# First chunk of the short convolution: token tiles 0 to 3 turned before the second and third weight splits, products of a whole half after them

## The chip, the cores and the metric

The kernel runs on one core of one Trainium2 chip. The metric is device time in microseconds of one execution of the whole kernel. A profiled execution gives a span, from the first to the last instruction, and its own time a little above it.

## The reference, cut to what matters

The model is a two-layer decoder trunk on 1024 tokens of width 1024. Layer 0 mixes with retention and sparse attention, layer 1 with a gated short convolution, and a mixture of experts follows each. The change lies at the start of layer 1's mixer:

```python
h = h + hierarchical_moe(xn, ...)          # layer 0's experts; the sum is done here, per token tile
xn = rms_norm(h, mix_norm_g[1])
def odd_mixer(xn, w_in, conv_w, conv_b, w_out):
    gate_b, gate_c, h = jnp.split(xn @ w_in, 3, axis=-1)
    u = gate_c * h
    y = causal_depthwise_conv(u, conv_w, width=3) + conv_b
    return (gate_b * y) @ w_out
```

## The kernel before, in words

The stage is `mix_and_conv` (L1720). Its tokens are 8 tiles of 128 rows (`NT` is 8). The product `xn @ w_in` is computed transposed: for a block i of 128 output columns (a chunk; there are 8), three weight blocks j = 0, 1, 2 (the parts C, h and B of `w_in`) are multiplied with all 1024 turned tokens, in two halves of 512 tokens. To keep float32 accuracy each operand is split in a high and a low part, and three products are summed over 8 slices k: 24 matmuls of 128x512 for one (i, j, half). So a chunk has 144 of them.

Before chunk 0 can be multiplied, each token tile t goes through this chain, which crosses three engines:

- VectorE `mix(t)` (L1845): residual row tile plus the two gated expert rows, two instructions.
- ScalarE `squares(t)` (L1789, L1791): squares with a row sum into the buffer `xn[t % 2]`, and the root. It waits for `mixed` and for `turned` of tile t - 2, whose buffer it overwrites.
- VectorE `invert(t)` (L1853): reciprocal of the root.
- ScalarE `scale_rows(t)` (L1795): the normed rows, into `xn[t % 2]`.
- TensorE `turn(t)` (L1917): 8 transposes into the one PSUM buffer `ps_t`. It waits for `normed` of t and for `x_low` of t - 1, since `ps_t` must have been read.
- ScalarE `take_turned(t)` (L1799): the high part from `ps_t`. VectorE `rest(t)` (L1858): the low part.

The weights of chunk 0 are split too: `high(0, j)` on ScalarE (L1807, 8 instructions) and `low(0, j)` on VectorE (L1864, 8 instructions). In the kernel before, `high(0, 1)` and `high(0, 2)` stand after the tiles 1 and 2 on ScalarE, `low(0, 1)` and `low(0, 2)` after `rest(1)` and `rest(2)` on VectorE. Each engine executes its own instructions in the order in which they are written, so this order by hand sets everything; waits are on semaphores.

TensorE's order before: tiles 0 to 4 are turned; then the 72 matmuls of the first half (tokens 0 to 511) run in six groups of 12, with `turn(5)`, `turn(6)` and `turn(7)` after the first, third and fifth group; then it waits for all eight low parts and runs the 72 matmuls of the second half. Then follow the chunks 1 to 7 in a loop, each with 144 matmuls. Chunk 1 waits for `low(1, 0)`, which on VectorE stands behind the convolution of chunk 0 (L1875 to L1880).

SyncE's queue stores the mixed rows tile by tile (L1759), waits for these stores and for `normed` of all eight tiles, and then loads the weights of chunk 1 and of later ones (L1780) where the rows had been.

Of the kernel before, what the change touches and what calls it, by code (L numbers as in the profile page):

```python
# [25 lines left out]
NT = S // P  # L26
KT = D // P
# [1692 lines left out]
def mix_and_conv(nc, name, ahead_rows, mix_ahead, gates, mix_out, cst, w, conv_w, conv_b, zT_hi, zT_lo, z_places, ahead, region):  # L1720

    PARTS, YA = mix_ahead.PARTS, mix_ahead.YA
    with Pool_(nc, name) as m:
        raw = region.conv_weights()
        xin, x_loaded = ahead_rows.rows, ahead_rows.loaded
# [26 lines left out]
        with nc.Block() as block:  # L1754
# [28 lines left out]
            @block.scalar  # L1783
            def _(act):
                def squares(t):
                    act.wait_ge(mixed, t + 1)
                    if t >= 2:
                        act.wait_ge(turned, t - 1)
                    act.activation(xn[:, t % 2, :], xin[:, t, :], ACT.Square, accum_out=ssq[:, t:t + 1]).then_inc(summed, 1)  # L1789
                    act.wait_ge(summed, t + 1)  # L1790
                    act.activation(root[:, t:t + 1], ssq[:, t:t + 1], ACT.Sqrt, bias=eps[:], scale=1.0 / D).then_inc(rooted, 1)  # L1791

                def scale_rows(t):
                    act.wait_ge(inverted, t + 1)
                    act.activation(xn[:, t % 2, :], xin[:, t, :], ACT.Copy, scale=rstd[:, t:t + 1]).then_inc(normed, 1)  # L1795

                def take_turned(t):
                    act.wait_ge(turned, t + 1)
                    act.activation(xT_hi[:, :, t * P:(t + 1) * P], ps_t[:], ACT.Copy).then_inc(x_high, 1)  # L1799

                def high(i, j):

                    act.wait_ge(raw_loaded[j], 16 * i + 16)
                    act.wait_ge(product[j], i)
                    here = raw_0 if isinstance(i, int) and i == 0 else raw
                    for k in range(KT):
                        last = act.activation(w_hi[:, j, k, :], here[:, j, k, :], ACT.Copy, scale=gains_T[:, k:k + 1])  # L1807
                    last.then_inc(hi_ready[j], 1)

                def body(i, first, more):  # L1810
                    if not first:
                        for j in (1, 2):
                            high(i, j)
                    act.wait_ge(product[0], i + 1)
                    act.wait_ge(u_ready, i)
                    act.activation(c_sb[:], ps[:, 0, :], ACT.Copy).then_inc(c_out, 1)
                    if more:
                        high(i + 1, 0)
                    act.wait_ge(z_ready, i + 1)
                    act.activation(zT_hi[:, ds(i, 1), :], z_sb[:].unsqueeze(1), ACT.Copy).then_inc(z_hi, 1)  # L1820

                act.wait_ge(eps_ready, 1)
                act.activation(root[:, 0:1], eps[:], ACT.Sqrt)
                act.wait_ge(mix_ahead.gain_loaded, 16)
                high(0, 0)
                for t in range(NT):
                    squares(t)
                    if t:
                        take_turned(t - 1)
                    scale_rows(t)  # L1830
                    if t in (1, 2):
                        high(0, t)
                take_turned(NT - 1)
                body(0, True, True)
                with act.Fori(1, KT - 1) as i:
                    body(i, False, True)
                body(KT - 1, False, False)

            @block.vector
            def _(dve):  # L1840
                def mix(t):
                    dve.wait_ge(x_loaded[t], 16)
                    dve.wait_ge(ya_loaded[t % YA], 32 * (t // YA + 1))
                    for c in range(2):
                        last = dve.scalar_tensor_tensor(xin[:, t, :], ya[:, t % YA, c, :], gates[:, t + c * NT:t + c * NT + 1],  # L1845
                                                        xin[:, t, :], ALU.mult, ALU.add)
                        if c == 0:
                            dve.drain()
                    last.then_inc(mixed, 1)

                def invert(t):
                    dve.wait_ge(rooted, t + 1)
                    dve.reciprocal(rstd[:, t:t + 1], root[:, t:t + 1]).then_inc(inverted, 1)  # L1853

                def rest(t):
                    at = slice(t * P, (t + 1) * P)
                    dve.wait_ge(x_high, t + 1)
                    dve.tensor_tensor(xT_lo[:, :, at], ps_t[:], xT_hi[:, :, at].bitcast(F32), ALU.subtract).then_inc(x_low, 1)  # L1858

                def low(i, j):  # L1860
                    dve.wait_ge(hi_ready[j], i + 1)
                    here = raw_0 if isinstance(i, int) and i == 0 else raw
                    for k in range(KT):
                        last = dve.scalar_tensor_tensor(w_lo[:, j, k, :], here[:, j, k, :], gains_T[:, k:k + 1],  # L1864
                                                        w_hi[:, j, k, :].bitcast(F32), ALU.mult, ALU.subtract)
                    last.then_inc(lo_ready[j], 1)

                def body(i, first, more):
                    if not first:
                        for j in (1, 2):  # L1870
                            low(i, j)

                    dve.wait_ge(c_out, i + 1)
                    dve.wait_ge(product[1], i + 1)
                    dve.tensor_tensor(u_sb[:, 2:S + 2], c_sb[:], ps[:, 1, :], ALU.mult).then_inc(u_ready, 1)  # L1875
                    dve.drain()
                    dve.tensor_scalar(y_sb[:], u_sb[:, 2:S + 2], taps[:, ds(i, 1), 2], bias[:, ds(i, 1)], ALU.mult, ALU.add)
                    dve.drain()
                    for j in (1, 0):
                        dve.scalar_tensor_tensor(y_sb[:], u_sb[:, j:S + j], taps[:, ds(i, 1), j], y_sb[:], ALU.mult, ALU.add)  # L1880
                        dve.drain()

                    if more:
                        low(i + 1, 0)
                    dve.wait_ge(product[2], i + 1)
                    dve.wait_ge(z_hi, i)
                    dve.tensor_tensor(z_sb[:], y_sb[:], ps[:, 2, :], ALU.mult).then_inc(z_ready, 1)
                    dve.wait_ge(z_hi, i + 1)
                    dve.tensor_tensor(zT_lo[:, ds(i, 1), :], z_sb[:].unsqueeze(1), zT_hi[:, ds(i, 1), :].bitcast(F32),
                                      ALU.subtract).then_inc(z_lo, 1)  # L1890

                dve.memset(eps[:], EPS).then_inc(eps_ready, 1)
                dve.memset(u_sb[:, 0:2], 0.0)
                mix(0)
                low(0, 0)
                for t in range(NT):
                    if t + 1 < NT:
                        mix(t + 1)
                    invert(t)
                    if t:  # L1900
                        rest(t - 1)
                    if t in (2, 3):
                        low(0, t - 1)
                rest(NT - 1)
                dve.wait_ge(taps_loaded, 64)
                body(0, True, True)
                with dve.Fori(1, KT - 1) as i:
                    body(i, False, True)
                body(KT - 1, False, False)

            @block.tensor
            def _(pe):
                def turn(t):
                    pe.wait_ge(normed, t + 1)
                    pe.wait_ge(x_low, t)
                    for k in range(KT):
                        last = pe.transpose(ps_t[:, k, :], xn[:, t % 2, k * P:(k + 1) * P], cst.ident[:])  # L1917
                    last.then_inc(turned, 1)
# [10 lines left out]
                    if half == 1:  # L1929
                        last.then_inc(product[j], 1)  # L1930

                first, second = range(KT // 2), range(KT // 2, KT)
                for t in range(5):
                    turn(t)
                multiply(0, 0, 0, first)
                turn(5)
                multiply(0, 0, 0, second)
                multiply(0, 1, 0, first)
                turn(6)
                multiply(0, 1, 0, second)  # L1940
                multiply(0, 2, 0, first)
                turn(7)
                multiply(0, 2, 0, second)
                pe.wait_ge(x_low, NT)
                for j in range(3):
                    multiply(0, j, 1)
# [1088 lines left out]
```

## Time and profile before

| | us |
|---|---|
| median of 3 runs | 1938.13 (1936.12 to 1938.7) |
| profiled execution, its own time | 1937.61 |
| its span | 1936.0 |
| TensorE busy | 1760.8 (91%) |
| VectorE busy | 1195.7 (62%) |
| ScalarE busy | 923.4 (48%) |
| first turn in the stage of the convolution | at 1136.87 |
| first product of it | at 1160.25 |
| last product of it | ends 1428.44 |

Times in the rows are microseconds from the start of the span. PE is TensorE's matmul, PEld its weight load, DVE is VectorE, ACT ScalarE, SP the sync engine's queue. PEclk is the TensorE clock that was granted, as a share of 2.4 GHz: 0.50 is the low level of 1.2 GHz, 1.00 the full one. A group's mean duration is longer than the distance from one matmul to the next, since they are pipelined.

### The profile page before, as it was taken

What the parts mean: (1) busy time and instruction counts of PE and PEld (TensorE: products, weight loads), DVE (VectorE), ACT (ScalarE), POOL (GpSimd) and SP (SyncE); (2) the same over time, 40 slices, a digit from 0 to 9 for tenths busy, and PEclk for the clock granted to TensorE, in tenths of its full rate; (3) what the DMA queues carried; (4) which work ended last, traced back from release to release, by engine and by line L of the source; (5) the groups of instructions that cost most, each with busy time, mean ns of one, the idle gap of its engine ahead of it and who ended that gap; (6) DMA issues with size and microseconds to landing.
All of it is one profiled execution on the core that took longest, in us unless ns stands there. A gap on an engine that the chain in (4) does not pass through costs nothing. (4 is left out here: it accounts for less than half of the span.)

```text
span 1936.0 us, 29504 instructions
## 1 busy us (share of the span) xinstructions
PE 1760.8 (91%) x11387; PEld 1406.8 (73%) x11388; DVE 1195.7 (62%) x1766; ACT 923.4 (48%) x1164; POOL 329.2 (17%) x267
## 2 busy tenths in 40 slices
PE   8999999778999999799999929999999969999990
PEld 6888888756667787578787727888877748888770
DVE  3323554466666455699998864343435559999884
ACT  5212332333444422488888753232312148888870
POOL 0000000021000011244443200000000124344420
PEclk9999999899999999799999959999999979999995
DMA  5433334702000353889999772111224289999976
GB/s 194 154 120 125 117 110 128 154 11 78 2 2 2 107 185 117 312 345 374 376 371 371 299 261 76 44 46 52 76 96 175 99 335 354 374 383 374 370 275 270
DMA packets 145840, 373.36 MB, mean 193 GB/s; under 512 B 41014, under 2 KB 75966, under 8 KB 120974
## 3 DMA queue, kind: packets, MB, share of 16 engines
q1 hardware_dynamic: 114134, 308.34, 43.7%
q0 software_dynamic: 22368, 45.47, 6.6%
q10 hardware_dynamic: 9216, 17.93, 2.5%
q8 instruction: 77, 1.26, 0.3%
q14 instruction: 45, 0.37, 0.1%
HBM read 330.11 MB, written 75.10 MB: 209 GB/s over the span
## 5 line engine op out<-in xcount | busy, mean ns | idle before, releaser
L1530 PE MATMUL ex_ps_h<-odd_split 128*128 128x512 f32 x768 | 195.1, 405 | 6.9 <-DVE odd_split L1659 6.8
L1530 PE MATMUL ex_ps_h<-even_split 128*128 128x512 f32 x768 | 194.6, 404 | 7.4 <-DVE even_split L1659 7.3
L1530 PEld LDWEIGHTS ex_ps_h<-even_split 128*128 128x128 f32 x768 | 141.5, 191 | 46.2 <-DVE even_split L1659 12.7
L1530 PEld LDWEIGHTS ex_ps_h<-odd_split 128*128 128x128 f32 x768 | 141.8, 191 | 45.6 <-DVE odd_split L1659 13.3
L588 PE MATMUL in_ps<-in_w_hi,in_xT_hi 128*128 128x512 f32 (+1 forms) x440 | 170.3, 387 | 0.8 <-DVE in_xT_lo L466 0.8
L588 PE MATMUL in_ps<-in_w_lo,in_xT_hi 128*128 128x512 f32 (+1 forms) x440 | 167.0, 379 | 0.0
L588 PE MATMUL in_ps<-in_w_hi,in_xT_lo 128*128 128x512 f32 (+1 forms) x440 | 165.4, 376 | 0.0
L1927 PE MATMUL conv_ps<-conv_xT_hi,conv_w_hi 128*128 128x512 f32 x384 | 150.7, 392 | 1.9 <-DVE conv_w_lo L1864 1.9
L1927 PE MATMUL conv_ps<-conv_xT_hi,conv_w_lo 128*128 128x512 f32 x384 | 150.1, 391 | 0.0
L1927 PE MATMUL conv_ps<-conv_xT_lo,conv_w_hi 128*128 128x512 f32 x384 | 150.1, 391 | 0.0
L475 DVE TENSOR_SCALAR in_stage<-in_ps,in_rstd 128x512 f32<-128x512 f32 (+1 forms) x56 | 40.0, 715 | 156.5 <-PE in_ps L588 156.5
L2732 ACT ACTIVATE att_prob<-att_ps_s 128x512 f32<-128x512 f32 x114 | 66.8, 595 | 120.5 <-PE att_ps_s L2659 119.2
L588 PEld LDWEIGHTS in_ps<-in_w_hi,in_xT_hi 128*128 128x128 f32 x440 | 82.7, 188 | 17.5 <-DVE in_xT_lo L466 1.3
L588 PEld LDWEIGHTS in_ps<-in_w_hi,in_xT_lo 128*128 128x128 f32 x440 | 82.8, 188 | 17.2
L588 PEld LDWEIGHTS in_ps<-in_w_lo,in_xT_hi 128*128 128x128 f32 x440 | 82.5, 188 | 14.4
L2760 DVE TENSOR_REDUCE att_low<-att_ps_m 128x2 f32<-128x768 f32 (+7 forms) x80 | 72.0, 914 | 26.5 <-PE att_ps_m L2624 24.1
L1927 PEld LDWEIGHTS conv_ps<-conv_xT_hi,conv_w_hi 128*128 128x128 f32 x384 | 72.7, 189 | 17.3 <-DVE conv_w_lo L1864 2.3
L1551 PE MATMUL ex_ps_y<-even_split,ex_h_hi 128*128 128x512 f32 x256 | 83.6, 408 | 1.6 <-DVE ex_h_lo L1673 1.6
L1126 PE MATMUL out_ps_o<-even_split,even_x_hi 128*128 128x512 f32 x256 | 82.7, 405 | 2.5 <-DVE even_x_lo L1056 2.5
L1551 PE MATMUL ex_ps_y<-odd_split,ex_h_hi 128*128 128x512 f32 x256 | 83.4, 407 | 1.6 <-DVE ex_h_lo L1673 1.6
L1927 PEld LDWEIGHTS conv_ps<-conv_xT_hi,conv_w_lo 128*128 128x128 f32 x384 | 72.5, 189 | 15.3
L1927 PEld LDWEIGHTS conv_ps<-conv_xT_lo,conv_w_hi 128*128 128x128 f32 x384 | 72.5, 189 | 14.9
(375 smaller groups left out, 3945.4 us busy)
## 6 DMA issues: line engine op xcount, KB each, us to landing
all_region<-in_moe_w_gate SPq DMA_DIRECT2D x16, 1024.0 KB
all_region<-in_moe_w_up SPq DMA_DIRECT2D x16, 1024.0 KB
all_region<-in_moe_w_down SPq DMA_DIRECT2D x16, 1024.0 KB, 13.5
experts_w_gu<-in_moe_w_gate SPq DMA_DIRECT2D x16, 1024.0 KB
experts_w_gu<-in_moe_w_up SPq DMA_DIRECT2D x16, 1024.0 KB
experts_w_d<-in_moe_w_down SPq DMA_DIRECT2D x16, 1024.0 KB
slot_rows<-slots SPq DMA_DIRECT2D x32, 512.0 KB, 5.2
all_region<-in_ev_w_in SPq DMA_DIRECT2D x12, 1024.0 KB
```

Of the source, the lines that this page charges most:

```text
L475: dve.tensor_scalar(stage[:, q % 4, 0:n], ps[:, q % BANKS, 0:n], rstd[:, t:t + 1], None, ALU.mult).then_inc(staged, 1)
L588: last = pe.matmul(ps[:, q % BANKS, 0:n], a[:, k, at], w_part[:, b % 2, k, 0:n], start=(k == 0 and j == 0), stop=(k == KT - 1 and j == 2))
L1126: last = pe.matmul(ps_o[:, t % 2, cols], a[:, k, :], w_part[:, b, k, :], start=(k == 0 and j == 0), stop=(k == KT - 1 and j == 2))
L1530: last = pe.matmul(ps_h[:, u % 2, :], a[:, u % 2, k, :], w[:, k, :], start=(k == 0 and j == 0), stop=(k == KT - 1 and j == 2))
L1551: last = pe.matmul(ps_y[:, at], a[:, u % 2, k, :], w[:, k, at], start=(k == 0 and j == 0), stop=(k == DE // P - 1 and j == 2))
L1927: last = pe.matmul(ps[:, j, at], w_part[:, j, k, :], x_part[:, k, at], start=(k == 0 and q == 0), stop=(k == KT - 1 and q == 2))
L2732: act.activation(prob[:, c % 4, :], ps_s[:, c % 2, :], ACT.Exp).then_inc(exped, 1)
L2760: dve.tensor_reduce(low[:, n % 2, b, hs[0]:hs[-1] + 1], src, X, ALU.max, negate=True).then_inc(reduced, 1)
```

## The change

Half of the token tiles (0 to 3) are normed and turned ahead of the second and third weight splits. TensorE turns tiles 0 to 3, waits for their low parts, and multiplies the first half in groups of 24, with `turn(4)`, `turn(5)` and `turn(6)` after the three groups and `turn(7)` directly after `turn(6)`. On ScalarE `take_turned(t)` of the tiles 4 to 7 moves behind `scale_rows(t)` of the same tile; before it stood behind `squares(t + 1)`.

```diff
+    FIRST_TILES = NT // 2
...  scalar
-                for t in range(NT):
+                for t in range(FIRST_TILES):
                     squares(t)
                     if t:
                         take_turned(t - 1)
                     scale_rows(t)
-                    if t in (1, 2):
-                        high(0, t)
-                take_turned(NT - 1)
+                take_turned(FIRST_TILES - 1)
+                high(0, 1)
+                for t in range(FIRST_TILES, NT):
+                    squares(t)
+                    scale_rows(t)
+                    if t == FIRST_TILES:
+                        high(0, 2)
+                    take_turned(t)
...  vector
-                for t in range(NT):
-                    if t + 1 < NT:
+                for t in range(FIRST_TILES):
+                    if t + 1 < FIRST_TILES:
                         mix(t + 1)
                     invert(t)
                     if t:
                         rest(t - 1)
-                    if t in (2, 3):
-                        low(0, t - 1)
-                rest(NT - 1)
+                rest(FIRST_TILES - 1)
+                mix(FIRST_TILES)
+                for t in range(FIRST_TILES, NT):
+                    invert(t)
+                    if t < FIRST_TILES + 2:
+                        low(0, t - FIRST_TILES + 1)
+                    if t + 1 < NT:
+                        mix(t + 1)
+                    rest(t)
...  tensor
-                first, second = range(KT // 2), range(KT // 2, KT)
-                for t in range(5):
+                for t in range(FIRST_TILES):
                     turn(t)
-                multiply(0, 0, 0, first)
-                turn(5)
-                multiply(0, 0, 0, second)
-                multiply(0, 1, 0, first)
-                turn(6)
-                multiply(0, 1, 0, second)
-                multiply(0, 2, 0, first)
-                turn(7)
-                multiply(0, 2, 0, second)
+                pe.wait_ge(x_low, FIRST_TILES)
+                for j in range(3):
+                    multiply(0, j, 0)
+                    turn(FIRST_TILES + j)
+                turn(NT - 1)
                 pe.wait_ge(x_low, NT)
```

The number of instructions of each kind stays as it was; SyncE's and GpSimd's code is not touched.

## Rows read from the trace of the kernel before

**Rows 1.** The page: busy time, share of the span, instructions.
```profile
PE 1760.8 (91%) x11387; PEld 1406.8 (73%) x11388; DVE 1195.7 (62%) x1766; ACT 923.4 (48%) x1164; POOL 329.2 (17%) x267
```

**Rows 2.** Engines in stretches: stretch, length, busy (instructions), clock, DMA share, GB/s.
```profile
1137.00:1160.00 23.00, 9.03 (x39) 7.51 (x40) 19.40 (x33) 19.40 (x39) 0.00 (x0) 0.50 0.82 272
1160.00:1180.00 20.00, 20.00 (x94) 16.68 (x93) 7.76 (x10) 9.87 (x13) 0.00 (x0) 0.89 0.34 110
...
1300.00:1428.00 128.00, 128.00 (x566) 106.02 (x565) 51.09 (x111) 33.37 (x96) 0.00 (x0) 1.00 0.16 49
1600.00:1880.00 280.00, 277.38 (x1332) 222.19 (x1331) 252.41 (x174) 237.91 (x204) 107.42 (x56) 1.00 0.93 363
```

**Rows 3.** Instructions in order of time, TensorE: start, duration, what [idle before].
```profile
1141.51 1.97 PE L1917 MATMUL conv_ps_t<-all_ident,odd_zT_lo_again 128*128 128x128 f32 x8 [2.67 <-DVE conv_xT_lo L1858]
...
1158.66 1.94 PE L1917 MATMUL conv_ps_t<-all_ident,odd_zT_lo_again 128*128 128x128 f32 x8 [3.92 <-ACT odd_zT_lo_again L1795]
1160.25 0.78 PE L1927 MATMUL conv_ps<-conv_xT_hi,conv_w_hi 128*128 128x512 f32 x1
...
1164.23 0.40 PE L1927 MATMUL conv_ps<-conv_xT_hi,conv_w_hi 128*128 128x512 f32 x1
...
1164.93 1.04 PE L1917 MATMUL conv_ps_t<-all_ident,odd_zT_lo_again 128*128 128x128 f32 x8
...
1171.28 1.03 PE L1917 MATMUL conv_ps_t<-all_ident,odd_zT_lo_again 128*128 128x128 f32 x8
...
1177.63 1.03 PE L1917 MATMUL conv_ps_t<-all_ident,odd_zT_lo_again 128*128 128x128 f32 x8
...
1181.26 0.39 PE L1927 MATMUL conv_ps<-conv_xT_hi,conv_w_hi 128*128 128x512 f32 x1
...
1199.65 0.50 PE L1927 MATMUL conv_ps<-conv_xT_hi,conv_w_hi 128*128 128x512 f32 x1 [1.88 <-DVE conv_w_lo L1864]
```

**Rows 4.** The same, ScalarE.
```profile
1140.84 2.44 ACT L1807 ACTIVATE conv_w_hi<-slot_rows,all_mix_gains_T 128x128 fp32r<-128x128 f32 x8
...
1151.57 1.15 ACT L1795 ACTIVATE odd_zT_lo_again<-all_region,conv_rstd 128x1024 f32<-128x1024 f32 x1 [0.37 <-DVE conv_rstd L1853]
...
1166.01 1.03 ACT L1799 ACTIVATE conv_xT_hi<-conv_ps_t 128x1024 fp32r<-128x1024 f32 x1 [1.95 <-PE conv_ps_t L1917]
1166.93 1.14 ACT L1795 ACTIVATE odd_zT_lo_again<-all_region,conv_rstd 128x1024 f32<-128x1024 f32 x1
1167.97 1.05 ACT L1789 ACTIVATE odd_zT_lo_again<-all_region 128x1024 f32<-128x1024 f32 x1
...
1169.14 0.29 ACT L1791 ACTIVATE conv_root<-conv_ssq,conv_eps 128x1 f32<-128x1 f32 x1
```

**Rows 5.** The same, VectorE.
```profile
1141.07 2.63 DVE L1845 SCALAR_TENSOR_TENSOR all_region<-slot_rows,all_gates,all_region 128x1024 f32<-128x1024 f32 x2
...
1151.38 0.16 DVE L1853 RECIPROCAL conv_rstd<-conv_root 128x1 f32<-128x1 f32 x1
...
1152.57 2.18 DVE L1864 SCALAR_TENSOR_TENSOR conv_w_lo<-slot_rows,all_mix_gains_T,conv_w_hi 128x128 fp32r<-128x128 f32 x8
...
1167.07 1.22 DVE L1858 TENSOR_TENSOR conv_xT_lo<-conv_ps_t,conv_xT_hi 128x1024 fp32r<-128x1024 f32 x1 [1.53 <-ACT conv_xT_hi L1799]
```

**Rows 6.** Stretches as in Rows 2, at idle gaps of TensorE and behind them.
```profile
806.40:808.50 2.10, 0.02 (x1) 0.06 (x1) 2.10 (x3) 2.07 (x2) 0.00 (x0) 1.00 0.99 400
809.30:812.60 3.30, 3.30 (x9) 2.57 (x8) 3.30 (x2) 0.00 (x0) 0.00 (x0) 0.50 0.69 214
...
1197.70:1199.70 2.00, 0.12 (x2) 0.05 (x1) 2.00 (x9) 0.00 (x0) 0.00 (x0) 1.00 0.00 0
...
1428.40:1432.40 4.00, 0.07 (x2) 0.06 (x1) 2.44 (x2) 1.11 (x2) 0.07 (x1) 0.76 0.00 0
1432.40:1437.30 4.90, 4.90 (x12) 3.84 (x13) 3.07 (x3) 3.65 (x2) 1.88 (x8) 0.50 0.79 256
```

**Rows 7.** Line 1780 (weight loads): issue to landing.
```profile
DMA to landing us min/median/max: 3.7/3.8/7.5
```

## The prediction

> **What bounds the kernel now.** I read the page's busy times first: TensorE is busy 91% of the span [rows 1], so the question is where it idles and where its clock is low. The stretches give that by stage. From 1137 to 1160 us TensorE is busy 9.0 of 23 us at clock 0.50, while ScalarE and VectorE are busy 19.4 us each: the turning of the first token tiles is bound by the chain over three engines, not by TensorE. From 1160 on TensorE has no gap; from 1300 to 1428 it is busy for the whole stretch at full clock [rows 2]. The order of time shows the seams: the fifth turn at 1158.66, the first product at 1160.25, the turns of the tiles 5, 6 and 7 at 1164.93, 1171.28 and 1177.63 between products without idle time, the second half from 1181.26, and one wait of 1.88 us before chunk 1, for `low(1, 0)` [rows 3]. So the time at which the second half starts (1181.26) sets everything behind it, and I work that out for the new order. Behind it nothing starts by a clock of its own: the weight loads wait for splits, and the experts' stage has TensorE busy 277.4 of 280 us at full clock with the DMA at 0.93 [rows 2]. I let a shift pass through whole.
>
> **The front part: a gain.** `high(0, 1)` (2.44 us) [rows 4] and `low(0, 1)`, `low(0, 2)` (2.18 us each), and `mix(4)` (2.63 us) [rows 5] leave the way of tiles 2 and 3, and the fifth turn is no longer ahead of the products. Up to `turn(1)` at 1141.51 nothing changes. From there what is left of a tile's chain is: turn 1.97 us at the low clock, 0.04 to the high part, 1.03, 0.03 to the low part, 1.22, and 0.15 to the next turn, 4.4 us [rows 3 to 5]. The other branch (squares, root, reciprocal, scaling) runs beside it: the root of tile 3 is ready near 1147.0 and its scaling, behind the high part of tile 2, ends near 1150.0, before the low part of tile 2 (1150.2). So `turn(2)` starts near 1145.95, `turn(3)` near 1150.35, its low part ends near 1154.65, and the first product starts near 1154.9 instead of 1160.25 [rows 3]: **-5.35 us**. Bounds: -6.0 with no 0.15 between steps, -4.5 if each of the three steps takes 0.3 more.
>
> **The middle: covered.** At full clock 24 products and a turn take 1177.63 - 1171.28 = 6.35 us; a turn and 12 products take 1181.26 - 1177.63 = 3.63, so 12 products are 2.72 and a turn among products is 0.91. The first 12 products take 1164.93 - 1160.25 = 4.68, since the clock goes from low to full only 4.0 us after the first of them: 1.96 more than 2.72 [rows 3]. With the same rise, the new order has `turn(4)` at 1154.9 + 4.68 + 2.72 = 1162.3, `turn(5)` at 1168.65, `turn(6)` at 1175.0. Queued against that:
> - VectorE: `mix(4)` 1154.55 to 1157.2, reciprocal of tile 4 at 1158.7 (after squares and root, 1.46 us), `low(0, 1)` until 1161.0, needed at 1163.2: slack 2.2. `mix(5)` until 1163.6, low part of tile 4 until 1165.7, `low(0, 2)` until 1168.1, needed at 1169.5: slack 1.4. `mix(6)` until 1170.6, low part of tile 5 until 1172.0, `mix(7)` 1172.25 to 1174.9.
> - ScalarE: `high(0, 1)` 1153.3 to 1155.7, squares of tile 4 at 1157.2 behind `mix(4)`, `high(0, 2)` until 1162.4, high part of tile 4 from 1163.4, squares of tile 5, scaling until 1167.1 (needed 1168.65: slack 1.5), scaling of tile 6 until 1173.5 (needed 1175.0: slack 1.5).
> So these moves cost nothing, hidden by 24 products each. If that cover is gone they cost what they slip beyond 1.4 us; the fewest are 0, the most I take is one `mix`, 2.6 us.
>
> **The end of the first half: a loss.** Now `turn(7)` follows `turn(6)` directly, and it needs `normed` of tile 7. On ScalarE `squares(7)` stands behind `take_turned(6)`, which waits for `turn(6)`. No product is left to run in between, since the second half waits for all low parts. From the start of `turn(6)`: turn 1.04, 0.05, then 0.92 of the high part before squares may start (the distance of 1166.01 and 1166.93), 1.46 from squares to the end of the root (1167.97 to 1169.43), 0.05, reciprocal and its signal 0.19 (1151.38 to 1151.57), scaling 1.15, 0.08 [rows 3 to 5]: `turn(7)` starts 4.94 after `turn(6)`, a gap of **3.90 us**. Then the turn 1.04, and from its end the high part (0.04 + 1.03), the low part (0.03 + 1.22) and 0.15: a gap of **2.47 us**, which before lay under 12 products. `mix(7)` is ready at 1174.9 against squares at 1177.0 and adds nothing.
>
> The sum from the first product to the second half: before 1181.26 - 1160.25 = 21.0 us, with three turns of 0.91. Now four turns, two at 0.91 and two bare at 1.04, and both gaps: 21.0 + (1.82 + 2.08 - 2.73) + 3.90 + 2.47 = 28.55. The second half would start at 1154.9 + 28.55 = 1183.45, **+2.2 us** against 1181.26.
>
> **The clock: a second loss.** What does an idle gap do to the granted clock? At 806.4 TensorE idles 2.08 us at clock 1.00; in the stretch 809.3 to 812.6, in the middle of dense matmuls, the clock is 0.50. At 1428.4 it idles 3.93 us, and from 1432.4 to 1437.3 matmuls run at 0.50. After the 1.88 us before 1199.65 it stays at 1.00 [rows 6, 3]. Here two gaps, 3.90 and 2.47, stand with only 1.04 us of transposes between them, so I expect the low level (1.2 GHz) when the second half starts. `turn(7)` itself then takes 1.97 instead of 1.04, if the drop has come by then: 0 to 0.93, I take half, 0.5. The low stretch in running products was 3.3 us at least (809.3), 4.0 (1160.25 to 1164.23) and 4.9 (1432.4 to 1437.3) [rows 3, 6]; 4.0 us of it cost 1.96, so 3.0 to 6.0 us cost 1.5 to 2.9, and I take 4.5 us: 2.2. Together **+2.7 us**.
>
> The Trainium skill ("TensorE: Matmul & The Clock Gate", section "Why this matters for your kernels") advises no idle gaps over about 3 us between bursts of matmuls. By that rule the first gap alone would bring the low clock and the second alone would not; the trace is stricter, with a drop behind 2.08 us. The rule makes the same sum as the rows as long as the first gap comes out above 3 us.
>
> **What is late next.** `sp.wait_ge(normed, NT)` is met near 1179.8 instead of 1174.4, so the weights of chunk 1 are issued some 5.3 us later, near 1180.2. They land within 7.5 us of issue [rows 7], by 1187.7 at the latest; `high(1, 0)` asks for them after the copy of C, near 1189.5. Hidden, by 2 us; were it not, a microsecond or two would be added ahead of `low(1, 0)`. The store of the last tile (`mix(7)` at 1174.9 instead of 1165.4) ends before 1180. The wait of 1.88 us before chunk 1 hangs on `product[1]` of the second half and stays.
>
> **Sum.** -5.35 + 7.55 + 2.7 = +4.9 us. The profiled execution took 1937.6, so 1942.5; its time lies 0.5 below the median of the runs, 1938.1, which would give 1943.0. I predict 1942.8 us.
>
> **The rivals.**
> - The clock holds over both gaps, or the gap ahead of `turn(7)` is under 2 us. Then only +2.2: about 1940.1. For it: the clock stayed over 1.88 us [rows 6]. Against it: 3.90 and 2.47 are longer, and what stands between them is short. 11%.
> - The middle is not covered: `low(0, 2)` or the scaling of tile 5 or 6 comes later than the products before it end, since the slack is 1.4 us and several waits are chained. It costs up to 2.6 more: about 1944.8. For it: ScalarE and VectorE are the busier engines here [rows 2]. Against it: every single slack is positive. 9%.
> - The delay is taken up behind the convolution, by a stage whose transfers don't wait for it: about 1938.2. For it: DMA 0.93 in the experts' stage. Against it: TensorE leaves only 2.6 of 280 us idle there [rows 2], so there is next to nothing to take it up. 6%.
> - Other side, not slower: turns at 4.4 us distance instead of 5.8 and the short bursts around the gaps are enough for the clock. Then the clock is full from `turn(2)` on: 2 x 0.93 for two turns and 1.96 for the first products, 3.8 us gained, and nothing is lost at the gaps: -5.35 - 3.8 + 7.55 = -1.6, about 1936.5. It decides where a turn of 2 us in every 4.4 counts as activity enough. For it: the share of busy time in the turns goes from 34% to 45%. Against it: over 1137 to 1160, with 9.0 of 23 us busy, the clock never rose [rows 2]. 4%.
>
> My forecast has 70%, and its own range is 1940.8 to 1945.2 (the low clock at both ends, the front part at both ends).
>
> **How the numbers follow.** The range is 1938.9 to 1946.2: it takes in the rival of the held clock and that of the uncovered middle, and leaves out the last two. What a measurement of this kernel tells from no change is about 0.2%, 3.9 us, so the line to "slower" is near 1942.0. Most of the forecast's own case and of the uncovered middle lie above it, some 0.60 in all; the lower part of it, the held clock and the absorbed delay lie within, 0.35; beyond -3.9 us there is the mechanism of the other side with a faster front, 0.05.
>
> **What would show it.** In the changed trace: the first product near 1154.9 and the turns 4.4 us apart; `turn(7)` with some 3.9 us idle before it, whose releaser is the scaling on ScalarE; the next product with some 2.5 us idle before it, released by the low part; clock 0.50 for 3 to 6 us from there; the second half's start near 1183.5 to 1184.4; products of the middle without idle time; the same 1.9 us before chunk 1; and the end of the last product some 4.9 us later. The prediction is wrong if the first product comes before 1153 or after 1156.5, if a gap stands before `turn(5)` or `turn(6)`, or if the delay at the last product isn't found again at the end.

## The result, and the profile after

| | before | changed |
|---|---|---|
| median of 15 runs each, us | 1938.13 (1931.54 to 1940.82) | 1942.72 (1938.88 to 1952.24) |
| ratio, 95% interval | | 1.0026 (1.0017 to 1.0036) |
| profiled execution, its own time, us | 1937.61 | 1940.31 |

The changed kernel is slower by 0.26% (4.6 us by the medians, 3.3 to 7.0 us by the interval of the ratio). A second set of runs on another occasion gave 1.0035 (1.0019 to 1.0052). The profiled execution lies 2.4 us below its median, and the trace says why: the convolution's stage began at 1124.75 us instead of 1127.02, by small differences far ahead of it. So I count inside the stage from here on. The first turn comes 9.85 us after the stage's first VectorE instruction in both profiles; times below are from the first turn.

TensorE in order of time, changed kernel (start, duration, what, idle before it and its releaser); they answer to [rows 3]:

```profile
1134.60 1.97 PE L1929 MATMUL conv_ps_t<-all_ident,odd_zT_lo_again 128*128 128x128 f32 x8 [21.71 <-ACT odd_zT_lo_again L1796]
1139.23 1.97 PE L1929 MATMUL conv_ps_t<-all_ident,odd_zT_lo_again 128*128 128x128 f32 x8 [2.67 <-DVE conv_xT_lo L1864]
...
1148.06 1.94 PE L1929 MATMUL conv_ps_t<-all_ident,odd_zT_lo_again 128*128 128x128 f32 x8 [2.46 <-DVE conv_xT_lo L1864]
1152.37 0.80 PE L1939 MATMUL conv_ps<-conv_xT_hi,conv_w_hi 128*128 128x512 f32 x1 [2.37 <-DVE conv_xT_lo L1864]
...
1159.37 1.03 PE L1929 MATMUL conv_ps_t<-all_ident,odd_zT_lo_again 128*128 128x128 f32 x8
...
1165.71 1.03 PE L1929 MATMUL conv_ps_t<-all_ident,odd_zT_lo_again 128*128 128x128 f32 x8
...
1172.06 1.03 PE L1929 MATMUL conv_ps_t<-all_ident,odd_zT_lo_again 128*128 128x128 f32 x8
1176.94 1.97 PE L1929 MATMUL conv_ps_t<-all_ident,odd_zT_lo_again 128*128 128x128 f32 x8 [3.85 <-ACT odd_zT_lo_again L1796]
1181.28 0.79 PE L1939 MATMUL conv_ps<-conv_xT_hi,conv_w_hi 128*128 128x512 f32 x1 [2.37 <-DVE conv_xT_lo L1864]
...
1202.05 0.50 PE L1939 MATMUL conv_ps<-conv_xT_hi,conv_w_hi 128*128 128x512 f32 x1 [1.89 <-DVE conv_w_lo L1870]
```

The gain and the loss stand in one column. The first product comes 17.8 us after the first turn instead of 23.4. The turns of tiles 4, 5 and 6 have no idle time before them. Then come the two gaps, 3.85 and 2.37 us, with one slow turn (1.97 us) between. The second half starts at 46.7 instead of 44.4, and chunk 1 at 67.5 instead of 62.8.

ScalarE in the first gap, changed kernel; they answer to [rows 4]:

```profile
1173.13 1.02 ACT L1800 ACTIVATE conv_xT_hi<-conv_ps_t 128x1024 fp32r<-128x1024 f32 x1 [2.56 <-PE conv_ps_t L1929]
1174.05 1.05 ACT L1790 ACTIVATE odd_zT_lo_again<-all_region 128x1024 f32<-128x1024 f32 x1
...
1175.22 0.29 ACT L1792 ACTIVATE conv_root<-conv_ssq,conv_eps 128x1 f32<-128x1 f32 x1
1175.74 1.15 ACT L1796 ACTIVATE odd_zT_lo_again<-all_region,conv_rstd 128x1024 f32<-128x1024 f32 x1 [0.23 <-DVE conv_rstd L1859]
```

Between the end of `turn(6)` and the start of `turn(7)` ScalarE does the high part of tile 6, the squares, the root and the scaling of tile 7, one after another.

Stretches of the changed kernel (columns as in Rows 2); they answer to [rows 2, 6]:

```profile
1134.60:1152.30 17.70, 7.81 (x32) 6.26 (x32) 9.05 (x11) 12.38 (x21) 0.00 (x0) 0.50 0.86 266
1155.50:1173.00 17.50, 17.50 (x90) 14.59 (x88) 14.57 (x27) 11.38 (x22) 0.00 (x0) 1.00 0.24 96
1173.10:1176.90 3.80, 0.00 (x0) 0.00 (x0) 1.39 (x2) 3.50 (x5) 0.00 (x0) 0.87 0.28 109
1181.30:1186.10 4.80, 4.80 (x11) 3.78 (x12) 0.00 (x0) 0.00 (x0) 0.00 (x0) 0.50 0.66 158
1186.20:1200.00 13.80, 13.80 (x62) 11.21 (x60) 4.81 (x5) 3.36 (x9) 0.00 (x0) 1.00 0.00 0
1203.30:1206.50 3.20, 3.20 (x9) 2.42 (x8) 1.22 (x1) 3.20 (x10) 0.00 (x0) 0.50 0.57 165
1604.00:1884.00 280.00, 277.32 (x1330) 221.88 (x1330) 253.09 (x174) 237.54 (x202) 107.50 (x56) 1.00 0.93 363
```

The clock falls in the first gap (0.87 is the mean over it), stays at 0.50 (1.2 GHz) for the first 4.8 us of the second half, and goes to 1.00 (2.4 GHz). From the second half's start to chunk 1 it takes 20.8 us instead of 18.4: 2.4 us for the low clock. The sixth line is one that I had not counted on: behind the wait of 1.89 us ahead of chunk 1 the clock is low again. From the start of chunk 1 to the end of the last product it takes 230.4 us instead of 228.8, so the last product ends 6.2 us later after the first turn than before. The experts' stage is as it was.

### The profile page after: what moved, and what is told of

The parts are those of the page before. It is cut to its first block and busy times, and to the rows that moved or that the text cites. A ratio compares the mean times of both kernels' runs of the same rounds, so it can differ in the third digit from the quotient of the medians.

```text
span 1938.6 us, 29505 instructions
## 1 busy us (share of the span) xinstructions
PE 1761.9 (91%) x11388; PEld 1406.4 (73%) x11388; DVE 1197.4 (62%) x1766; ACT 923.5 (48%) x1164; POOL 330.0 (17%) x267
## 6 DMA issues: line engine op xcount, KB each, us to landing
experts_w_d<-in_moe_w_down SPq DMA_DIRECT2D x16, 1024.0 KB, 15.8
```

## The experiments

All were timed against the kernel before in five rounds. The last columns are from one profile each: idle time ahead of `turn(7)` and ahead of the second half, and the time from the stage's first VectorE instruction to the first product of chunk 1. This last measure does not depend on what happened ahead of the stage, and it counts a first turn that comes late.

| kernel | ratio (95%) | gap 1, us | gap 2, us | stage to chunk 1, us | against before, us |
|---|---|---|---|---|---|
| before | 1 | none | none | 72.6 | |
| changed | 1.0026 (1.0017 to 1.0036) | 3.85 | 2.37 | 77.3 | +4.7 |
| changed again | 1.0035 (1.0019 to 1.0052) | 3.86 | 2.37 | 77.2 | +4.5 |
| gaps filled | 1.0009 (0.9995 to 1.0023) | 0.2 | none | 75.5 | +2.9 |
| gap alone | 1.0021 (1.0009 to 1.0033) | none | 2.37 | 76.4 | +3.8 |
| squares first | 1.0017 (1.0003 to 1.0032) | 2.68 | 2.37 | 76.7 | +4.0 |
| spread | 1.0007 (0.9992 to 1.0023) | 1.08 | none | 73.0 | +0.3 |
| ahead | 0.9991 (0.9976 to 1.0005) | 1.43 | none | 70.9 | -1.7 |
| before, long fillers | 1.0005 (0.9991 to 1.0018) | none | none | 76.1 | +3.5 |
| ahead, long fillers | 1.0004 (0.9987 to 1.0020) | 1.46 | none | 75.4 | +2.8 |
| tight | 0.9986 (0.9975 to 0.9997) | none | none | 68.2 | -4.5 |
| tight, fillers | 0.9970 (0.9957 to 0.9982) | none | none | 66.4 | -6.3 |
| tight, held | 0.9969 (0.9955 to 0.9983) | none | none | 66.1 | -6.5 |

**Gaps filled.** What costs the time, the waiting in the gaps or the clock behind them? `warm_up(..., n)` issues n matmuls whose product nobody reads (fillers); a line of L115 in a profile is one of them.

```diff
                 for j in range(3):
                     multiply(0, j, 0)
                     turn(FIRST_TILES + j)
+                warm_up(pe, ps[:, 2, COLS:2 * COLS], w_hi[:, 2, 0, :], xT_hi[:, 0, 0:COLS], 16)
                 turn(NT - 1)
+                warm_up(pe, ps[:, 2, COLS:2 * COLS], w_hi[:, 2, 0, :], xT_hi[:, 0, 0:COLS], 10)
                 pe.wait_ge(x_low, NT)
```

> The changed kernel with 16 filler matmuls of 128x512 (3.6 us at full clock) in the gap before turn(7) and 10 (2.3 us) in the gap before the second half; they write a PSUM bank that the second half overwrites, and change nothing that is computed. My theory (of the +4.9 us forecast, 2.7 are the low clock after two gaps): turn(7) starts where it did, the clock stays 1.00, turn(7) takes 1.04 instead of 1.97 us, the second half starts 45.7 us after the first turn instead of 46.7 and its first products run at full clock, chunk 0 ends 62.3 us after the first turn instead of 65.6; the kernel is 3 us faster than the changed one, +2 us (+0.10%) over the one before. Rival (the clock is not what costs; the loss is all waiting): no shorter than the changed kernel, +0.26%.

Gaps filled, TensorE in order of time at the tail, and then stretches of it:

```profile
1182.47 3.90 PE L115 MATMUL conv_ps<-conv_xT_hi,conv_w_hi 128*128 128x512 f32 x16
1186.58 1.09 PE L1929 MATMUL conv_ps_t<-all_ident,odd_zT_lo_again 128*128 128x128 f32 x8 [0.20 <-ACT odd_zT_lo_again L1796]
1187.43 2.57 PE L115 MATMUL conv_ps<-conv_xT_hi,conv_w_hi 128*128 128x512 f32 x10
1190.05 0.50 PE L1939 MATMUL conv_ps<-conv_xT_hi,conv_w_hi 128*128 128x512 f32 x1
```

```profile
1181.70:1190.00 8.30, 8.09 (x43) 6.31 (x41) 2.61 (x3) 4.53 (x6) 0.00 (x0) 1.00 0.36 122
1190.10:1206.00 15.90, 15.90 (x70) 13.17 (x71) 4.36 (x4) 3.36 (x9) 0.00 (x0) 1.00 0.27 66
1160.70:1166.50 5.80, 5.80 (x14) 4.56 (x15) 4.18 (x10) 4.03 (x10) 0.00 (x0) 0.50 0.46 184
```

The turn still starts 4.90 us after `turn(6)` (4.88 in the changed kernel): the wait is the same, filled or not. But it takes 1.09 us instead of 1.97, the clock is 1.00 throughout, and from the second half's start to chunk 1 it takes 18.5 us instead of 20.8. So filling the gaps recovers 0.9 + 2.3 = 3.2 us. The stage measure shows only 1.8 of it, because in this profile the low clock at the start of the products lasted 5.9 us instead of 3.0 and cost 1.3 us more. The chunk did not end at 62.3 as expected but at 63.8 for that reason. The ratio fell from 1.0026 to 1.0009, as it should; but the two intervals overlap, so the timing alone does not prove it, and the 3.2 us rest on the rows of one profile each; against the second profile of the changed kernel it would be 2.0.

**Gap alone.** The kernel before, with `turn(7)` behind the last group:

```diff
                 multiply(0, 1, 0, second)
-                multiply(0, 2, 0, first)
+                multiply(0, 2, 0)
                 turn(7)
-                multiply(0, 2, 0, second)
```

> The kernel before with one thing altered: turn(7) stands behind all products of the first half instead of ahead of the last 12, so only the gap of the low part before the second half is there (2.4 us), and no gap before turn(7). My theory, by the rows of before (a drop behind 2.1 us of idle time): second half 46.9 us after the first turn (44.4 before), low clock for 3 to 5 us behind it in most executions, chunk 0 ends 65.2 us after the first turn (60.9 before), +4.3 us (+0.22%). Rival, by the rule that only gaps over about 3 us bring the low clock: clock 1.00 throughout, chunk 0 ends at 63.4, +2.5 us (+0.13%).

Gap alone, stretches: the gap, what follows it, and then the rest of the second half:

```profile
1181.30:1183.60 2.30, 0.00 (x0) 0.00 (x0) 1.23 (x1) 1.02 (x1) 0.00 (x0) 1.00 0.14 32
1184.20:1187.50 3.30, 3.30 (x9) 2.54 (x8) 0.00 (x0) 0.00 (x0) 0.00 (x0) 0.50 0.00 0
1187.60:1201.00 13.40, 13.40 (x60) 11.07 (x59) 4.16 (x4) 3.36 (x9) 0.00 (x0) 1.00 0.00 0
```

Behind a single gap of 2.37 us, with 17 us of dense matmuls at full clock ahead of it, the clock was low. From the second half's start to chunk 1 it took 20.1 us instead of 18.4. The stage is 3.8 us longer and the kernel 0.21% slower. The Trainium skill ("TensorE: Matmul & The Clock Gate", section "Why this matters for your kernels") advises no idle gaps over about 3 us between bursts of matmuls; this trace shows that a shorter one, 2.37 us, can bring the low clock too. It is one profile, and the timing alone would not tell: without the low clock 0.13% was expected, and the interval begins at 0.09%.

**Squares first.** The changed kernel; the squares of tile 7 leave the first gap:

```diff
                 for t in range(FIRST_TILES, NT):
-                    squares(t)
+                    if t < NT - 1:
+                        squares(t)
                     scale_rows(t)
...
+                    if t == NT - 2:
+                        squares(NT - 1)
                     take_turned(t)
...
+                    if t == NT - 2:
+                        invert(NT - 1)
                     rest(t)
```

> The changed kernel with squares(7) ahead of take_turned(6) on ScalarE and invert(7) ahead of rest(6) on VectorE; TensorE's order as changed. My theory (the first gap is the chain high part, squares, root, scaling): squares leave the gap, and what bounds turn(7) is the low part of tile 6: gap ahead of turn(7) 2.5 us instead of 3.85, gap behind it 2.4 as before; both are under 3 us but the clock still goes low, as it did behind the single gap of 2.37 us; first product of chunk 1 some 66.1 us after the first turn (67.5 changed, 62.8 before), +0.18% against before. Rival (two gaps under 3 us leave the clock at 1.00): 63.7 us, +0.05%.

Squares first, TensorE at the tail, and a stretch from the fall of the clock on:

```profile
1178.94 1.06 PE L1935 MATMUL conv_ps_t<-all_ident,odd_zT_lo_again 128*128 128x128 f32 x8 [2.68 <-DVE conv_xT_lo L1867]
1182.38 0.79 PE L1945 MATMUL conv_ps<-conv_xT_hi,conv_w_hi 128*128 128x512 f32 x1 [2.37 <-DVE conv_xT_lo L1867]
```

```profile
1176.30:1178.90 2.60, 0.00 (x0) 0.00 (x0) 1.39 (x2) 2.24 (x4) 0.00 (x0) 1.00 0.36 143
1180.60:1187.40 6.80, 5.02 (x12) 3.96 (x13) 1.23 (x1) 0.47 (x1) 0.00 (x0) 0.50 0.88 226
```

The first gap shrinks from 3.85 to 2.68 us, and its releaser is now the low part on VectorE instead of the scaling on ScalarE. So the squares of tile 7 were part of the longer gap, as the prediction had it. The clock still fell, but only behind `turn(7)`, which took 1.06 us; the second half took 20.8 us to chunk 1, as in the changed kernel. In this profile two gaps under 3 us (2.68 and 2.37) brought the low clock as the pair of 3.85 and 2.37 did.

**Spread, ahead.** The changed kernel with TensorE's order 24 products, `turn(4)`, then 12, `turn(5)`, 12, `turn(6)`, 12, `turn(7)`, 12:

```diff
-                for j in range(3):
-                    multiply(0, j, 0)
-                    turn(FIRST_TILES + j)
-                turn(NT - 1)
+                multiply(0, 0, 0)
+                turn(4)
+                multiply(0, 1, 0, first)
+                turn(5)
+                multiply(0, 1, 0, second)
+                turn(6)
+                multiply(0, 2, 0, first)
+                turn(7)
+                multiply(0, 2, 0, second)
```

> The changed kernel with only TensorE's order altered: 24 products, turn(4), 12, turn(5), 12, turn(6), 12, turn(7), 12. My theory (the tail is the chain high part, squares, root, scaling behind take_turned, 3.9 us after each turn): each turn now waits, some 1.2 us of idle time before turns 5, 6 and 7, turns 4.9 us apart; the second half starts 43 to 44 us after the first turn (44.4 in the kernel before, 46.7 changed). No low clock, since no idle time is over 1.5 us: -1 us (-0.05%) against before; with a low clock +1 us. Rival (VectorE's and ScalarE's work is the bound in the middle, not the order): turns over 5.5 us apart, second half after 45.5 us or later, +0.1% or more.

Spread, TensorE in order of time, the turns 5, 6 and 7:

```profile
1164.88 1.09 PE L1929 MATMUL conv_ps_t<-all_ident,odd_zT_lo_again 128*128 128x128 f32 x8 [1.11 <-ACT odd_zT_lo_again L1796]
1171.23 1.09 PE L1929 MATMUL conv_ps_t<-all_ident,odd_zT_lo_again 128*128 128x128 f32 x8 [2.51 <-ACT odd_zT_lo_again L1796]
1176.18 1.09 PE L1929 MATMUL conv_ps_t<-all_ident,odd_zT_lo_again 128*128 128x128 f32 x8 [1.08 <-ACT odd_zT_lo_again L1796]
```

Two of the three turns wait 1.1 us, as expected; `turn(6)` waits 2.51, since on VectorE `low(0, 2)` stands ahead of `mix(6)`, and the squares of tile 6 wait for that. I had missed it: the result is +0.3 us in the stage, between theory and rival. By the rows most of the loss of the changed order is gone with TensorE's order alone; the timing (1.0007, 0.9992 to 1.0023) fits that, but overlaps the changed kernel's.

The ahead kernel has this order too, and on ScalarE the squares of tiles 5 and 6 stand ahead of the high part of the tile before. VectorE's order behind `rest(3)` becomes `mix(4)`, `mix(5)`, `invert(4)`, `low(0, 1)`, `mix(6)`, `invert(5)`, `rest(4)`, `low(0, 2)`, `invert(6)`, `rest(5)`, `mix(7)`, `rest(6)`, `invert(7)`, `rest(7)`.

```diff
-                    squares(t)
-                    scale_rows(t)
-                    if t == FIRST_TILES:
-                        high(0, 2)
-                    take_turned(t)
+                squares(4)
+                scale_rows(4)
+                high(0, 2)
+                for t in (5, 6):
+                    squares(t)
+                    take_turned(t - 1)
+                    scale_rows(t)
+                take_turned(6)
+                squares(7)
+                scale_rows(7)
+                take_turned(7)
```

> As the spread kernel, and the order on ScalarE and VectorE altered as well: squares(5) and squares(6) ahead of the high part of the tile before, mix one tile earlier. My theory: the front part's gain of 5.4 us is kept but for 2.3 us (mix(7) ends late, so turn(7) waits some 1.6 us): second half 41.4 us after the first turn, chunk 0 ends at about 58, -3 us (-0.16%) against before and 7 to 8 us faster than the changed kernel. Rival (the front part brings nothing that isn't given back, whatever the tail): second half at 44 us or later, 0.0% or more.

It came out at -1.7 us in the stage, and the timing (0.9991, to 1.0005) does not separate it from no change. The low clock at the first products lasted 5.5 us in its profile, 1.5 us longer than I had counted. `turn(7)` waited 1.43 us, near the 1.6 expected. The rival (44 us or later to the second half) does not fit this profile: 42.7.

**Tight.** VectorE and ScalarE have idle time in the front part of the changed kernel. The tight kernel uses it, with TensorE's order of the spread kernel:

```diff
+                high(0, 1)
                 take_turned(FIRST_TILES - 1)
-                high(0, 1)
...
+                mix(4)
                 rest(3)
-                mix(4)
```

Behind these, VectorE goes on with `low(0, 1)`, `invert(4)`, `mix(5)`, `mix(6)`, `invert(5)`, `low(0, 2)`, `rest(4)`, `invert(6)`, `mix(7)`, `rest(5)`, `invert(7)`, `rest(6)`, `rest(7)`; ScalarE with squares and scaling of tile 4, `high(0, 2)`, squares and scaling of tile 5, `take_turned(4)`, and so on, squares and scaling of each tile ahead of the high part of the tile before.

> The spread order on TensorE (turns 4 to 7 with 12 products between them), and VectorE's and ScalarE's idle time in the front part used: mix(4) ahead of rest(3), high(0, 1) ahead of take_turned(3); behind it mix(5), mix(6) and mix(7) and their squares as early as they can be. My theory (in the ahead kernel the late mix(7) costs 1.4 us and the low part of tile 4 costs 0.4): no idle time of TensorE from the first product to the second half; second half some 40 us after the first turn if the low clock ends 4 us into the products (44.4 before, 46.7 changed), first product of chunk 1 at 58.5 to 59.5, -3.5 us (-0.18%) against before. Rival (mix(4) in the front part delays rest(3), or VectorE stays the bound): no better than the ahead kernel, 61 us.

Tight, TensorE in order of time, from the first product to chunk 1:

```profile
1157.11 0.79 PE L1952 MATMUL conv_ps<-conv_xT_hi,conv_w_hi 128*128 128x512 f32 x1 [2.37 <-DVE conv_xT_lo L1871]
1164.30 1.03 PE L1942 MATMUL conv_ps_t<-all_ident,odd_zT_lo_again 128*128 128x128 f32 x8
1167.92 1.04 PE L1942 MATMUL conv_ps_t<-all_ident,odd_zT_lo_again 128*128 128x128 f32 x8
1171.90 1.06 PE L1942 MATMUL conv_ps_t<-all_ident,odd_zT_lo_again 128*128 128x128 f32 x8 [0.19 <-DVE conv_xT_lo L1871]
1175.83 1.06 PE L1942 MATMUL conv_ps_t<-all_ident,odd_zT_lo_again 128*128 128x128 f32 x8
...
1197.88 0.62 PE L1952 MATMUL conv_ps<-conv_xT_hi,conv_w_hi 128*128 128x512 f32 x1 [1.88 <-DVE conv_w_lo L1877]
```

The first product is as early as in the changed kernel (17.6 us after the first turn), and the longest idle time up to the second half is 0.19 us; the second half starts at 39.9 and chunk 1 at 58.3. The stage is 4.5 us shorter than before. The timing says -0.14% (-0.25 to -0.03%), -2.7 us. So the front part's gain is real and can be kept; it was the tail that gave it back.

**Fillers.** In the front part the clock is 0.50, and each turn takes 1.94 to 1.97 us. Can it be raised there? The first fillers, 56 ahead of the first turn and 16 behind each of the turns 0 to 3 (16 to 26 in the kernel before), multiply the identity with itself:

```diff
+                warm_up(pe, ps[:, 2, COLS:COLS + P], cst.ident[:], cst.ident[:], 56)
                 for t in range(FIRST_TILES):
                     turn(t)
+                    warm_up(pe, ps[:, 2, COLS:COLS + P], cst.ident[:], cst.ident[:], 16)
```

> The ahead kernel with filler matmuls (identity by identity, 128x128) in the idle time of the front part: 56 before the first turn and 16 behind each of the turns 0 to 3. They write a PSUM bank that later work overwrites. My theory (clock 0.50 from the first turn on is a cost of its own): if the clock goes to 1.00 before the first turn, turns take 1.04 instead of 1.97 us each (3.7 us less up to the first product: 14 us after the first turn instead of 17.8), and the first 12 products 2.7 instead of 4.7 us (2 us less); first product of chunk 1 about 56 us after the first turn instead of 61.1, -5 us on the ahead kernel, -0.3 to -0.4% against before. Rivals: identity fillers don't raise the clock (then as the ahead kernel, -0.1%); or ScalarE and VectorE bind at once, and only the 2 us of the products come: -0.2%.

> The kernel before, with the same fillers in the idle time of its front part (56, then 16, 22, 26 and 26 between the turns), nothing else altered. My theory (there the chain of splits and mixes on ScalarE and VectorE binds, since two of the turns wait for the scaling): turns are only partly nearer to each other, 1 to 2 us gained, and the first products at full clock give 2 us: first product of chunk 1 at 59 us after the first turn instead of 62.8, -0.15 to -0.2%. If the clock is not raised: 62.8, 0.0%. If the low clock of the turns bound it wholly: 57, -0.3%.

Ahead, long fillers, TensorE in order of time (the first turn and the fillers around it) and a stretch with three of the turns' fillers in it:

```profile
1128.54 15.55 PE L115 MATMUL conv_ps<-all_ident 128*128 128x128 f32 x112 [11.97 <-PEq L78]
1143.93 1.04 PE L1940 MATMUL conv_ps_t<-all_ident,odd_zT_lo_again 128*128 128x128 f32 x8
1144.80 3.74 PE L115 MATMUL conv_ps<-all_ident 128*128 128x128 f32 x32
```

```profile
1150.00:1160.00 10.00, 10.00 (x92) 10.00 (x92) 3.21 (x4) 6.56 (x11) 0.00 (x0) 1.00 0.87 232
```

Both missed their numbers mainly for one reason: each such filler is two matmuls in the trace (56 of them are x112, 16 are x32), some 0.11 us apart at full clock, so it takes 0.22 us and not 0.11. TensorE never idled, and the fillers themselves held the turns up: the first by 5.5 us in the ahead kernel and 4.3 us in the kernel before, and the later ones by up to 0.9 us each. The clock did go to 1.00 and turns took 1.04 us. With 5.5 us of delay in it, the ahead kernel with fillers still was within noise of before. The next two kernels use about half the number:

> The tight kernel with fillers again (identity by identity), sized by their measured 0.22 to 0.24 us each at full clock: 26 before the first turn and 9 behind each of the turns 0 to 3. My theory (the earlier fillers, 56 and 16, were twice too long and delayed the first turn by 6 us and each later one by 0.9): the first turn comes no later, turns are 3.5 us apart instead of 4.4, the first 12 products take 2.7 us: first product of chunk 1 some 54 to 55 us after the first turn, -8 us (-0.4%) against before. Rival (ScalarE and VectorE bind once TensorE is faster): 57 us or more after the first turn, -0.25%; other rival (fillers that end in time don't keep the clock): as the tight kernel.

Tight with 26 and 9 fillers, TensorE in order of time, and its stretches around the first turn:

```profile
1136.26 1.27 PE L1942 MATMUL conv_ps_t<-all_ident,odd_zT_lo_again 128*128 128x128 f32 x8 [2.01 <-ACT odd_zT_lo_again L1796]
...
1144.33 1.06 PE L1942 MATMUL conv_ps_t<-all_ident,odd_zT_lo_again 128*128 128x128 f32 x8 [0.46 <-DVE conv_xT_lo L1871]
...
1147.86 1.06 PE L1942 MATMUL conv_ps_t<-all_ident,odd_zT_lo_again 128*128 128x128 f32 x8 [0.46 <-DVE conv_xT_lo L1871]
...
1162.83 1.06 PE L1942 MATMUL conv_ps_t<-all_ident,odd_zT_lo_again 128*128 128x128 f32 x8 [1.43 <-DVE conv_xT_lo L1871]
```

```profile
1126.00:1130.10 4.10, 3.72 (x17) 3.75 (x18) 2.66 (x4) 3.75 (x11) 0.00 (x0) 0.50 0.93 344
1137.10:1140.40 3.30, 3.30 (x18) 3.30 (x17) 2.41 (x4) 3.27 (x6) 0.00 (x0) 0.50 1.02 397
1140.50:1192.00 51.50, 46.65 (x259) 39.04 (x257) 31.18 (x49) 28.67 (x56) 0.00 (x0) 1.00 0.46 143
```

From the second on, the turns of the front part are 3.5 us apart, and the kernel is faster than the one before by 0.30% (0.18 to 0.43%). Chunk 1 begins 56.5 us after the first turn, not at 54 to 55: `turn(5)` now waits 1.43 us for the low part of tile 4, as the rival has it, and behind the 2.01 us of idle time ahead of the first turn the clock was low for 3.3 us.

> The tight kernel with fillers, with 33 instead of 26 ahead of the first turn (there 2.0 us of idle time were left, and the clock went low again for 3.4 us in the first turn), and 7 more (1.6 us) in the 1.88 us wait ahead of chunk 1, behind which the clock went low for 3.4 us in the profiles of five of eleven other kernels. My theory (that low stretch costs 1.6 us each time, in about half of the executions): first turn at 1.04 us, first product of chunk 1 some 55.5 us after the first turn instead of 56.5, last product 1.6 us less behind it where the low stretch would have come: 1 to 2 us faster than with 26 fillers, -0.35 to -0.4% against before. Rival (more fillers delay the first turn, as the 56 did): -0.25% or less.

The clock now stayed at 1.00 from the first turn to the last product in its profile, but 33 were 0.5 us too many: the first turn came 10.3 us after the stage's start. Chunk 1 began 55.8 us after it. The ratio, 0.9969 (0.9955 to 0.9983), is that of 26 fillers; the extra gain of 1 to 2 us is not shown.

> The changed kernel again, beside the tight kernels on one chip: +4 to +5 us (+0.21 to +0.26%) against before; in its profile one low stretch across the second half's start and, if it comes again, a second one behind the 1.9 us wait ahead of chunk 1.

The changed kernel again came at +0.35% (0.19 to 0.52%), above the expectation, which lies within the interval. Its profile has both low stretches.

## Why the prediction was right

Point by point, times from the first turn in the profile of the changed kernel:

- The front part: first product predicted at 18.0, measured 17.8; the gain is 5.6 us instead of 5.35. The chain of turn, high part and low part at 4.4 us a tile was right to 0.05 us between turns (4.43 and 4.40); the last step, from `turn(3)` to the first product, took 4.31 where 4.55 was taken.
- The middle: covered, as said. The slack of `low(0, 2)` and of the scalings was enough; TensorE idled at none of the turns 4 to 6. The spread kernel shows how near it was: with half of the products between turns, each of the turns 5 to 7 waits.
- The tail: gaps 3.90 and 2.47 predicted, 3.85 and 2.37 measured, with the releasers that were named. The squares-first kernel bears out the composition of the first.
- The clock: 2.7 us predicted, 0.93 for the turn and 2.4 for the second half measured, 3.3 together. Gaps filled recovers 3.2 by its rows. The half that I took for the turn was a guess between two outcomes; the profile happened to have the upper one. The second profile of the changed kernel has 1.72 us for that turn and 19.9 us from the second half's start to chunk 1: 0.7 and 1.5, together 2.2. So the 2.7 lies between the two, and the price scatters by a microsecond.
- The weight loads of chunk 1 and the wait ahead of it: hidden, and 1.89 us, as said.
- Sum: +4.9 predicted, +4.7 to chunk 1 measured, +4.6 in the medians. From the first turn to the end of the last product it is +6.2 and +6.1 in the two profiles of the changed kernel, not +4.9.

That the numbers agree so closely is in part luck. The interval of the ratio is 3.7 us wide. Two things were not in the sum: the low stretch behind the wait ahead of chunk 1 (1.6 us when it comes), and the scatter of the low clock at the first products, 3.0 to 6.0 us in these profiles (3.0 us in the changed kernel's first profile, against 4.0 in the rows of before, gave 0.4 us back; in its second profile the low clock there lasted some 5.6 us and took 0.8 us). One sign that the prediction had named can't be checked from single profiles: whether the delay at the last product is found again at the end. Behind the last product the kernel before took 507.6 us, the changed kernel 506.2 in one profile and 509.2 in the other. The low stretch behind that wait is in 5 of the 12 profiles that have the wait (changed twice, gap alone, squares first, tight) and not in 7, the kernel before among them. I can't tell from so few whether the changed orders make it more frequent; a part of the +4.6 may be this.

The rivals: the held clock did not happen in either profile of the changed kernel, the absorbed delay is refuted by the medians, the uncovered middle by the trace. The fourth rival, that turns at 4.4 us distance raise the clock by themselves, did not happen, but its price was of the right kind: with fillers that do raise it, the front part is 2 us shorter (the first product 15.8 us after the first turn instead of 17.8) and the products at full clock gain more.

## What to carry to other kernels

When a step is moved forward in a pipeline over several engines, work out the last element's chain as carefully as the first's: here 5.6 us were won where the products start, and lost again because the last turns had no products left to lie under. Keep some of the long engine's work behind the last short step, and sum each engine's own queue up to that point before choosing the order; the tight order wins from the same front part. Price an idle gap of TensorE of 2 us or more at more than its length: here 6.2 us of gaps cost another 3.3 us at the low clock behind them, and 2.2 us in a second profile. Take that as a chance and not as a certainty, as the next section shows.

## What the runs showed of the hardware

- How long a gap is does not decide alone whether the clock falls. Around 655 us, in a stage that no edit touches, each of the 13 profiles has the same idle gap of 2.46 us. Behind it the clock was 0.50 for some 3 us in 5 of them (before, gaps filled, squares first, tight with fillers, tight held) and stayed at 1.00 in 8. The wait of 1.9 us ahead of chunk 1 brought a low stretch of over 3 us in 5 of the 12 profiles that have it. My prediction read the rows of one execution as if a gap over 2 us always did it; it follows too that a single profile with or without a low stretch, as for the gap-alone kernel, shows what can happen and not how often. Stretches of the changed kernel, the gap and what follows, and then of the kernel before, 1.3 us behind the end of the same gap:

```profile
652.70:655.10 2.40, 0.00 (x0) 0.00 (x0) 1.23 (x1) 2.38 (x2) 0.00 (x0) 1.00 1.04 404
655.20:665.00 9.80, 9.80 (x47) 8.05 (x48) 8.36 (x6) 4.98 (x4) 1.81 (x1) 1.00 0.69 197
```

```profile
655.70:659.00 3.30, 3.30 (x10) 2.56 (x9) 3.30 (x2) 2.67 (x2) 0.00 (x0) 0.50 1.10 341
```

- A product of the float32 identity with itself (128x128) is two matmuls in the trace, 0.11 us apart at full clock. Where such fillers had raised the clock, the turns between them took 1.04 us at 2.4 GHz against 1.97 at 1.2 GHz; turns alone, 2 us in every 4.4, ran at 1.2 GHz throughout.
